# A two-block transformer kernel: entering the second block's layers one token tile at a time

**Profile.** How to read it: one execution, slowest core, us unless ns; L and a number is a source line. 1 busy time by engine, 2 the same in 40 slices (tenths; PEclk the granted TensorE clock), 3 DMA queues, 4 the chain that set the end, 5 groups by cost and what they waited for, 6 DMA issues and landing times.

```text
span 1767.2 us, 34126 instructions
## 1 busy us (share of the span) xinstructions
PE 1662.8 (94%) x15054; PEld 1527.0 (86%) x15054; DVE 1000.9 (57%) x1602; ACT 712.8 (40%) x1099; POOL 671.3 (38%) x539
## 2 busy tenths in 40 slices
PE   7999999899999999998999879999999799999997
PEld 7878988899979888987999778999998698999985
DVE  3255466777763354476777766663345567653245
ACT  3444544544445444444444444532223344332222
POOL 0644673000307635743000313425647406154546
PEclk9999999899999999998999979999999899999999
DMA  7422345777545323464775444533223444432322
GB/s 286 173 96 96 120 146 204 269 281 264 176 159 208 120 73 115 136 264 191 268 275 204 171 143 144 180 120 121 97 97 120 143 156 136 150 121 97 121 85 95
DMA packets 44147, 283.55 MB, mean 160 GB/s; under 512 B 5160, under 2 KB 5288, under 8 KB 14176
## 3 DMA queue, kind: packets, MB, share of 16 engines
q1 hardware_dynamic: 42336, 272.23, 43.6%
q0 software_dynamic: 1664, 9.15, 1.4%
HBM read 280.30 MB, written 1.06 MB: 159 GB/s over the span
## 4 chain that ended last, share of the span: by engine, by line
PE 80%; DVE 7%; POOL 6%; ACT 4%; issue 2%; DMA 0%; DVEq 0%; POOLq 0%; SPq 0%; ACTq 0%
PE ps L532 78%; PE ps L540 3%; POOL part0l L2667 2%; POOL part1l L2667 2%; ACT part1h L2226 1%; ACT part0h L2226 1%; DVE Xl L1278 1%; DVE gates L1966 1%; DVE part1l L1263 1%; DVE part0l L1263 0%; ACT Xh L2226 0%; DMA hid<-in_xT 0%; ACT gates L2223 0%; POOL x L2702 0%; ACT Z L2223 0%
## 5 line engine op out<-in xcount | busy, mean ns | idle before, releaser
L532 PE MATMUL ps<-Xh,part0h 128*128 128x256 f32 x1080 | 320.8, 297 | 9.7 <-DVE Xl L1278 7.9
L2226 ACT ACTIVATE part0h<-ring 128x1024 fp32r<-128x1024 f32 (+2 forms) x218 | 216.3, 1041 | 272.4 <-PE ps L532 265.4
L2667 POOL TENSOR_TENSOR part1l<-ring,part1h 128x512 fp32r<-128x512 f32 x194 | 254.0, 1341 | 159.6 <-ACT part1h L2226 159.6
L532 PE MATMUL ps<-Xl,part0h 128*128 128x256 f32 x1080 | 312.7, 290 | 0.0
L532 PE MATMUL ps<-Xh,part0l 128*128 128x256 f32 x1080 | 312.4, 289 | 0.0
L2226 ACT ACTIVATE part1h<-ring 128x1024 fp32r<-128x1024 f32 x218 | 216.2, 1040 | 235.1 <-PE ps L532 234.2
L2667 POOL TENSOR_TENSOR part0l<-ring,part0h 128x512 fp32r<-128x512 f32 x184 | 245.0, 1364 | 170.4 <-ACT part0h L2226 170.3
L532 PE MATMUL ps<-Xh,part1h 128*128 128x256 f32 x984 | 286.8, 291 | 5.9 <-DVE Xl L1278 4.1
L532 PE MATMUL ps<-Xl,part1h 128*128 128x256 f32 x984 | 280.0, 285 | 0.0
L532 PE MATMUL ps<-Xh,part1l 128*128 128x256 f32 x984 | 279.8, 284 | 0.0
L532 PEld LDWEIGHTS ps<-Xh,part0h 128*128 128x128 f32 x1080 | 214.6, 199 | 19.1 <-DVE Xl L1278 9.6
(11 more groups left out here) (409 smaller groups left out, 3284.6 us busy)
## 6 DMA issues: line engine op xcount, KB each, us to landing
ring<-in_w SPq DMA_DIRECT2D x214, 1024.0 KB, 5.0
hid<-in_ada SPq DMA_DIRECT2D x36, 512.0 KB, 6.5
hid<-in_w SPq DMA_DIRECT2D x6, 1024.0 KB, 10.7
rows<-in_lnrow POOLq DMA_DIRECT2D x6, 1024.0 KB, 7.0
fqk<-in_ada SPq DMA_DIRECT2D x6, 512.0 KB, 6.7
cq<-in_ada SPq DMA_DIRECT2D x6, 512.0 KB, 5.9
gates<-in_c SPq DMA_DIRECT2D x2, 1536.0 KB, 7.5
plain<-in_w SPq DMA_DIRECT2D x2, 1024.0 KB, 7.0
```

What stands on the lines that cost most here:

```text
L532: return e.matmul(o, a, b, start=st, stop=sp)
L2226: return e.activation(o, a, ACT.Copy)
L2667: e.tensor_tensor(lo[:, o], raw[:, o], f32(hi[:, o]), ALU.subtract).then_inc(*G("low", m, h))
```

**Old kernel.**

| | before |
|---|---|
| time, median of 3 runs | 1766.43 us (1764.18 to 1768.93) |
| the profiled execution: its own time | 1769.02 us |
| its span in the trace | 1767.2 us |
| mean granted TensorE clock | 0.974 |
| TensorE matmul busy | 1662.8 us, 94% |
| VectorE busy | 1000.9 us, 57% |
| ScalarE busy | 712.8 us, 40% |
| GpSimd busy | 671.3 us, 38% |
| TensorE's share of the chain that ended last | 80% |

**Task.**

```python
def first_block(x, ...):
    for l in range(DEPTH):
        ...
        y = jnp.square(jax.nn.relu(x @ mlp_w_up[l])) @ mlp_w_down[l]
        x = layer_norm(DN_ALPHA * x + y, ln_g[l, 2], ln_b[l, 2])   # (x - mean) * rstd * g + b, by row
    return x

def rms_norm_2(x, g):
    return x * lax.rsqrt(jnp.mean(x * x, axis=-1, keepdims=True) + NORM_EPS) * g

def hybrid_layer(x, ...):
    h = rms_norm_2(x, norm_g) * (1.0 + scale) + shift
    proj = h @ w_in
    ...
    return x + gate * (merged @ w_out)

# second_block: two hybrid_layers, then rms_norm_2(x, final_g)
```

**Patch.** Three things, all about the passages into layer 0 and layer 1 of the second block and the end of the kernel.

- The last norm of the first block stays in natural rows: `x = (x - mean) * g`, then `x = x * rstd + b`, on VectorE for both tiles, with no `xh` in between. It is done for tile 0 ahead of the residual sum of tile 1.
- Sum of squares, root, scaling of rows and turns are done per token tile. The squares are ScalarE's in every passage and at the end, in place of VectorE's bn_stats. Column half 0 of each tile is VectorE's, half 1 ScalarE's. Tile 0's rows are scaled before the residual sum of tile 1 is complete. At the end of the kernel tile 0 is finished before the last residual sum of tile 1.
- The low parts of the four pieces of the output weights go from GpSimd to VectorE; that of the first block-two piece `rw6` of layer 0 goes from VectorE to GpSimd. ScalarE makes the high parts of `rw6` and `rw0` within the passage, earlier than before.

```diff
-    return key[0] in "hbo" and key != "h0_0" or key == "rw0" or (key, l) == ("rw6", 1)
+    return key[0] in "hb" and key != "h0_0" or key in ("rw6", "rw0")
...
 TensorE, prepare
-        turn_x(Z.xs, ("T", "h", l), *[[("xs", 0, h, l), ("xs", 1, h, l)] for h in range(2)])
+        for i in range(2):
+            for q in range(2):
+                t = ps.take(w, "T", "h", l, i, q)
+                w.wait_ge(*at["xs", i, q, l])
+                for m in range(4):
+                    last = turn(t[:, m * 128:(m + 1) * 128], Z.xs[:, i, (4 * q + m) * 128:(4 * q + m + 1) * 128])
+                last.then_inc(*P("T", "h", l, i, q))
...
 VectorE, end of the first block
-        add_and_norm(l, "dn", 2, PIECE[(l + 1, "fq") if l < L - 1 else (0, "rw6")])
...
+        for ch in range(2):
+            residual(l, "dn", 0, ch)
+        last_norm(l, 0)
+        residual(l, "dn", 1, 0)
+        sum_squares(0, 0)
+        scale_rows(0, 0)
+        residual(l, "dn", 1, 1)
+        last_norm(l, 1)
+        enter(0)
+
+    def last_norm(l, i):
+
+        variance(l, 2, i)
         w.wait_ge(*at["rows", 2, l])
...
+            e.scalar_tensor_tensor(out=x3[:, i, c], in0=x3[:, i, c], scalar=small[:, 24 + 2 * i:25 + 2 * i], in1=M.rows[:, c],
+                                   op0=ALU.subtract, op1=ALU.mult).then_inc(*V())
...
+        w.wait_ge(*at["rstd", "ln2", i, l])
...
+            e.scalar_tensor_tensor(out=x3[:, i, c], in0=x3[:, i, c], scalar=small[:, 30 + i:31 + i],
+                                   in1=M.rows[:, 1024 + 512 * h:1536 + 512 * h], op0=ALU.mult, op1=ALU.add).then_inc(
+                *V("x done", i, h, 0))
...
+    def enter(b):
+
+        modulate(b, 0)
+        sum_squares(b, 1)
+        low_of(b, 0, 0)
+        scale_rows(b, 1)
+        low_of(b, 0, 1)
+        modulate(b, 1)
+        for q in range(2):
+            low_of(b, 1, q)
...
 VectorE, end of a layer of the second block
+        for ch in range(2):
+            combine(l, 0, ch)
+        sum_squares(l + 1, 0)
+        if l < L - 1:
+            scale_rows(l + 1, 0)
+        combine(l, 1, 0)
+        if l == L - 1:
+            finish(0)
+        combine(l, 1, 1)
+        if l < L - 1:
+            enter(l + 1)
+    sum_squares(L, 1)
+    finish(1)
...
 ScalarE
+    def squares(b, i):
+
+        for h in range(2):
+            c = slice(512 * h, 512 * h + 512)
+            w.wait_ge(*at["x done", i, h, b])
+            act(M.mt[:, c] if b else xh3[:, i, c], x3[:, i, c], ACT.Square, scale=1 / 32,
+                accum_out=small[:, 36 + 2 * i + h:37 + 2 * i + h]).then_inc(*S("squares", i, b))
...
+    def enter(b):
+
+        split_to(PIECE[b, "rw6"])
+        squares(b, 0)
+        scale_rows(b, 0)
+        split_to(PIECE[b, "rw0"])
+        modulate(b, 0)
+        squares(b, 1)
+        high_of(b, 0, 0)
+        scale_rows(b, 1)
+        high_of(b, 0, 1)
+        modulate(b, 1)
+        for q in range(2):
+            high_of(b, 1, q)
...
 GpSimd, beginning of a layer of the second block
-        w.wait_ge(*at["rvar", l])
-        root(sc2[:, 4:6], sc2[:, 2:4], 2).then_inc(*G("rrstd", l))
+        if l == 0:
+            last_scale(0)
+        row_scale(l, 0)
+        split_to(PIECE[l, "rw6"])
+        if l == 0:
+            last_scale(1)
+        row_scale(l, 1)
         split_to(PIECE[l, "rw0"])
```

More of the change, by code:

```diff
@@ L1815, in mlp @@
         w.wait_ge(*at["x", "ln1", l])
-        add_and_norm(l, "dn", 2, PIECE[(l + 1, "fq") if l < L - 1 else (0, "rw6")])
         if l < L - 1:
+            add_and_norm(l, "dn", 2, PIECE[l + 1, "fq"])
             norm_turned(l, 2)
             return
+        for ch in range(2):
[7 more added lines that the diff above has]
+        enter(0)
@@ L1820, in mlp @@
+    def last_norm(l, i):
+        variance(l, 2, i)
         w.wait_ge(*at["rows", 2, l])
-        for i, h in ((1, 0), (1, 1), (0, 1)):
+        begun = []
+        for h in range(2):
             c = slice(512 * h, 512 * h + 512)
[L1823 to L1827, removed]
+            e.scalar_tensor_tensor(out=x3[:, i, c], in0=x3[:, i, c], scalar=small[:, 24 + 2 * i:25 + 2 * i], in1=M.rows[:, c],
+                                   op0=ALU.subtract, op1=ALU.mult).then_inc(*V())
+            begun.append(V.now())
+        w.wait_ge(*at["rstd", "ln2", i, l])
+        for h in range(2):
+            c = slice(512 * h, 512 * h + 512)
+            w.wait_ge(*begun[h])
+            e.scalar_tensor_tensor(out=x3[:, i, c], in0=x3[:, i, c], scalar=small[:, 30 + i:31 + i],
+                                   in1=M.rows[:, 1024 + 512 * h:1536 + 512 * h], op0=ALU.mult, op1=ALU.add).then_inc(
+                *V("x done", i, h, 0))
@@ new lines, in sum_squares, with scale_rows @@
+    def sum_squares(b, i):
+        w.wait_ge(*at["squares", i, b])
+        q = small[:, 36 + 2 * i:38 + 2 * i]
+        e.scalar_tensor_tensor(out=M.sc2[:, 2 + i:3 + i], in0=q[:, 0:1], scalar=1e-6, in1=q[:, 1:2], op0=ALU.add,
+                               op1=ALU.add).then_inc(*V("rvar", i, b))
+    def scale_rows(b, i):
+        w.wait_ge(*at["rrstd", i, b])
+        e.tensor_scalar(M.Z[b].xs[:, i, 0:512], x3[:, i, 0:512], M.sc2[:, 4 + i:5 + i], None, ALU.mult).then_inc(
+            *V("xs", i, 0, b))
@@ new lines, in modulate, with low_of @@
+    def modulate(b, i):
+        c_ = M.cst[:, b, :]
+        t, raw = bank("T", "h", b, i, 0), v(M.Z[b].turn[2 * i], c=4, n=128)
+        for c in range(4):
+            e.tensor_scalar(raw[:, c, :], t[:, c * 128:(c + 1) * 128], c_[:, 8 + c:9 + c], c_[:, c:c + 1], ALU.mult,
+                            ALU.add).then_inc(*V("Xraw", "h", b, i, 0))
+        ps.free(("T", "h", b, i, 0), V.now())
+    def low_of(b, i, q):
+        n_ = slice(i * 128, (i + 1) * 128)
+        w.wait_ge(*at["Xhi", "h", b, i, q])
+        low(v(M.Z[b].turn[2 * i + q], c=4, n=128), [h[:, 4 * q:4 * q + 4, n_] for h in X], "X", "h", b, 2 * q)
+        V.mark("X", "h", b, 2 * q + 1)
@@ L1844, in begins @@
             w.wait_ge(*at[q, what, l])
[L1846 to L1860, removed]
     def job2(l, name):
@@ L1931, in prepare @@
         V.mark("v", "begin", l)
[L1932 to L1941, removed]
+        if l == 0:
+            w.wait_ge(*done["first block"])
+            for q in "sg":
+                w.wait_ge(*at[q, "first block"])
         w.wait_ge(*V.now())
@@ L2174, in chunk, with combine, finish @@
         jobs.fill()
-    w.wait_ge(*done["first block"])
-    for q in "sg":
-        w.wait_ge(*at[q, "first block"])
+    def combine(l, i, ch):
+        t, tmp = bank("out", i, ch, l), (M.bt, M.kt)[ch].rearrange("p c n -> p (c n)")[:, 512 * i:512 * i + 512]
+        w.wait_ge(*at["grow", l])
+        e.tensor_tensor(tmp, t[:, :], M.grow[:, ch * 512:(ch + 1) * 512], ALU.mult).then_inc(*V())
+        ps.free(("out", i, ch, l), V.now())
+        o = x3[:, i, ch * 512:(ch + 1) * 512]
+        w.wait_ge(*V.now())
+        e.tensor_tensor(o, o, tmp, ALU.add).then_inc(*V("x done", i, ch, l + 1))
+    def finish(i):
+        w.wait_ge(*at["rrstd", i, L])
+        w.wait_ge(*at["fg"])
+        e.scalar_tensor_tensor(out=x3[:, i, :], in0=x3[:, i, :], scalar=sc2[:, 4 + i:5 + i], in1=M.fgr, op0=ALU.mult,
+                               op1=ALU.mult).then_inc(*V("out", i))
     for l in range(L):
@@ L2193, in vector_program @@
             merge(l, 2, j)
-        otmp = [t.rearrange("p c n -> p (c n)") for t in (M.bt, M.kt)]
         for j in range(4):
             use(l, f"out{j}")
[L2197 to L2214, removed]
+        for ch in range(2):
[11 more added lines that the diff above has]
+    finish(1)
 def scalar_program(w, K):
@@ L2487, in mlp, with scale_rows, modulate, high_of @@
                     act(M.cs[:, 0], v(M.Pr[0][:, 128:256], t=2, d=64), ACT.Sin).then_inc(*S("cs"))
-        split_to(PIECE[(l + 1, "fq") if l < L - 1 else (0, "rw6")])
-        layernorm(l, 2)
         if l < L - 1:
+            split_to(PIECE[l + 1, "fq"])
+            layernorm(l, 2)
             norm_turned(l, 2)
-            return
-        for i, h in ((1, 0), (1, 1), (0, 1), (0, 0)):
+    def squares(b, i):
+        for h in range(2):
             c = slice(512 * h, 512 * h + 512)
-            w.wait_ge(*at["x", i, h, "fast"])
-            act(xh3[:, i, c], x3[:, i, c], ACT.Square, scale=1 / 32,
-                accum_out=small[:, 36 + 2 * i + h:37 + 2 * i + h]).then_inc(*S("squares"))
+            w.wait_ge(*at["x done", i, h, b])
+            act(M.mt[:, c] if b else xh3[:, i, c], x3[:, i, c], ACT.Square, scale=1 / 32,
+                accum_out=small[:, 36 + 2 * i + h:37 + 2 * i + h]).then_inc(*S("squares", i, b))
+    def scale_rows(b, i):
+        w.wait_ge(*at["rrstd", i, b])
+        act(M.Z[b].xs[:, i, 512:1024], x3[:, i, 512:1024], ACT.Copy, scale=M.sc2[:, 4 + i:5 + i]).then_inc(*S("xs", i, 1, b))
+    def modulate(b, i):
+        c_ = M.cst[:, b, :]
+        w.wait_ge(*at["cst", b])
+        t, raw = bank("T", "h", b, i, 1), v(M.Z[b].turn[2 * i + 1], c=4, n=128)
+        for c in range(4):
```

(38 more changed lines are left out.)

**Outcome.** About level: a run takes 0.4% less time than it did.

The changed kernel took 1759.27 us (median of 9 runs, 1756.07 to 1760.4), the kernel before 1766.38 us (9 runs, 1762.71 to 1768.93). The ratio is 0.996, with a 95% interval of 0.995 to 0.997: faster by 7.1 us, which is 0.4%.

A forecast was written before the change was run, and what follows sets the result against it. TensorE was taken to bound the kernel, only shorter idle time in the passages counting. Gains of 5.4 (first passage, its weights apart), 0 and 3.9 us summed to 9.3, giving 1757.5 us, range 1752 to 1763.

The forecast's parts named there:

- The weights: Output products: without TensorE's waits for GpSimd's low parts, about 2.5 us less in each layer, 5 in all.
- The first passage: Down product's end to first projection, into layer 0: first projection at about 1026.2 instead of 1031.62, about 5.4 us less.
- The second passage: Layer 0 to layer 1: ScalarE's splits delay squares, first projection again at 1398.3; the weights' 2.5 us given back.
- The end: Kernel's end: tile 0 finished ahead takes 1.3 us off, faster weights 2.5 us, together about 3.9 us less.
- The sum: Whole kernel: 5.4 + 0 + 3.9 = 9.3 us less; handoffs may eat one or two, a freer second passage give as much.
- The way to a slower kernel: Both passages drawn out over 8 us by ScalarE's squares and splits, merges held up by weights: 1773 us; slower 0.03.

**Why the prediction was right in direction and its gain a little too large.**

The main cause of the 7.1 us is the smallest part of the change: the low parts of the output weights on VectorE in place of GpSimd. The kernel before with that line alone took 1760.38 us, 5.2 us less than before; the changed kernel without that line took 1764.85 us, within its interval the time of the kernel before. The whole rearrangement of the passages and of the end brought about 1 us net on top, which the intervals do not set apart from nothing: the first passage became shorter and the second longer by about as much.

Sizes below come from two sources: a passage's length, from the start of the last matmul ahead of it to the start of the first projection, and how far TensorE's matmuls start ahead of the same matmuls of the kernel before.

- The weights. The prediction reckoned with 2.5 us in each layer's output product, from TensorE's waits of 0.94 and 1.29 us, and some 0.3 elsewhere, for GpSimd's low parts. The starts of the same matmuls show 2.7 and 2.6 us, and the two pairs of kernels that differ in that line alone are 5.2 and 5.6 us apart. This step was right, and so was that VectorE has room there. It is not all gain: at the first output matmuls TensorE loses 1.2 to 1.4 us again in each layer, partly in a wait of 0.76 us for the merged rows' low part, which the 2.7 and 2.6 already contain. The traces point to the merges, which now stand behind VectorE's split of the first output piece (2.36 us): with the output weights' low parts back on GpSimd, VectorE has no such split there and the loss is absent. No run moved the merges alone.
- The first passage. The prediction walked the new order with the old durations and found 5.4 us less. From the last down matmul to the first projection the stretch went from 20.3 to 17.4 us, 2.9 us less. Against the one trace before, TensorE's matmuls have gained 3.9 us once the first projections, which run at the lower clock, are over; 0.7 of that is not the change's, as the kernel before with the weights' line alone gains it there with the old passage. This term was mis-sized, and what was missing is known: VectorE's scaling of 128x512 took 1.48 us in place of 0.48 and its subtraction 1.75 in place of 0.69, as GpSimd was splitting the weights of rw0 at the same time. With one wait more, which held GpSimd back until VectorE had finished the low parts of X, the same instructions took 0.48 and 0.69 and both passages became 2.1 us shorter; that kernel took 1753.76 us. Its first passage is 15.3 us, 5.0 less than before, close to the 5.4 of the prediction. The trace before had shown such a collision, behind the turns of the second passage, where four subtractions took 5.67 us.
- The second passage. The prediction said that the new order would give back layer 0's 2.5 us from the weights here, because ScalarE splits rw6 before tile 0's squares and rw0 before tile 1's. The passage became 3.9 us longer (11.7 to 15.6), and the lead of TensorE's matmuls fell by 2.7 us (by 3.4 against the kernel before with the weights' line alone). With this passage alone put back in the old order the kernel took 1755.89 us, 3.4 less than the changed one. The loss is the new order's and not bound to the weights: with the weights' low parts back on GpSimd the passage is 15.6 us too. The mechanism was the right one, with the collision beside it: with both splits moved behind the squares, on top of GpSimd held back, the passage shrank from 13.5 to 10.8 us and the kernel took 1751.0 us. Its absolute times were wrong on both sides: the first projection stood at 1399.36 before and not near 1398.2, and the passage after was 2.5 us longer than the 13.1 that the walk implies (1398.3 less 1387.7 - 2.5), 2.1 of it since VectorE's durations beside GpSimd were left out (13.5 with GpSimd held back).
- The end. Finishing tile 0 ahead was to give 1.3 us beyond the weights; it gave 1.8 (the last scaling starts 9.5 us earlier, the last matmul 7.7).
- The sum was 9.3 us, of which the handoffs might eat one or two. The two traces give, for first passage, weights, second passage, weights and end, 3.9 + 2.7 - 2.7 + 2.6 + 1.8 = 8.3; with 0.7 us taken off at each passage, which the kernel before with the weights' line alone gains there though its passages are the old ones, 6.9. The timed runs give 7.1 (the interval is 5 to 9 us). 1759.27 us lies inside the stated range, in its upper half. Taken so, the first passage gave about 2.2 us less than reckoned and the second cost 0.9 more than its 2.5; the weights (0.3) and the end (0.5) made up a part. The time is inside the range although the walk through both passages left the collision with GpSimd out.

The way to a slower kernel, that squares and splits in ScalarE's order draw out both passages, came half true: it happened in the second passage, with 3.9 us and not with enough to outweigh the rest, and the merges were held up by 1.2 to 1.4 us in each layer.

**What to carry to other kernels.**

Cutting a two-tile chain by tiles does not shorten it by the first tile's share when the second tile still runs through engines that execute in order: look at what each engine has queued ahead of the critical small operation (here splits of 1.1 and 2.0 us ahead of squares of 0.6), and at whether it waits there for a buffer that the critical work doesn't need. Give durations in such a walk the neighbour they will have: on VectorE a subtraction with two SBUF inputs, or a scaling from SBUF to SBUF, cost 1.0 to 1.1 us more in these passages while GpSimd was splitting, and single additions and merges elsewhere 0.3 to 1.0 more, so filler for GpSimd belongs beside PSUM work or behind the chain. And undo the parts of a bundled change one by one: here one line carried three quarters of the gain, and the large part had one passage that paid and one that cost.

**What the runs showed of the hardware that was not expected.**

- The collision costs both engines. Beside GpSimd's subtractions VectorE's went from 0.69 to 1.75 to 1.79 us (an added 1.1) and its scaling from 0.48 to 1.48 (an added 1.0); GpSimd's four went from 4.99 to 6.02 us. The Trainium skill, "SBUF — State Buffer", section "Who interferes with whom", calls the shared pair an exclusive lock and says of VectorE's 2-port modes that whoever issues first gets it for the whole instruction, while the other blocks. The added 1.0 to 1.1 us is less than one GpSimd subtraction of 128x512 (4.99 us for four, 1.25 each), which agrees with one such block per VectorE instruction; it is not proved by it.
- TensorE's stretch at the lower clock is not set by the gap alone. In the records TensorE was granted 1.2 GHz and not 2.4 for 23.9 us in and behind the first passage of the kernel before, and for 17.1 us in the changed one, where its idle time was in two pieces. But the kernel before with the output weights' line alone keeps the old first passage, with the same idle time of 13.9 us in one piece, and was at the lower level for 17.1 us too (13.7 and 3.4). In the second passage the two kernels with the old order, 11.7 us long in both, had 10.2 and 13.7 us, the changed kernel 17.1. So differences of a few us in such a stretch can be those of one execution. Matmuls of 128x256 started 0.21 us apart at the lower level and 0.12 us apart once the clock was back. The first projections of both passages run at the lower level, so a passage is paid for a little beyond its end.
